# Dilated attention of a decoder layer: the two heads of a tile one after the other, or together on halves of the array

## The chip, the core and the metric

One core of a Trainium2 chip runs the whole program. The metric is the device time of one execution in microseconds. The engines meant below are TensorE (PE, with its weight loads PEld), VectorE (DVE), ScalarE (ACT), GpSimd (POOL) and SyncE (SP), which issues the transfers. Each has its own queue, worked through in order; the kernel writes these queues by hand and ties them together by semaphores.

## What is computed

The reference is one step of a decoder layer for 512 prompt rows and 8 sample rows, width 1024: a half feed-forward layer, a mixer, a second half feed-forward layer, each between two norms. The mixer projects the normed rows once, to queries, keys and values of two attentions and to two gates:

```
u = pre_m(h);  [qA kA vA qB kB vB gA gB] = u @ w_in
oA = dilated sliding-window attention: 3 head groups with (window, dilation) =
     (128,1), (512,4), (2048,16), 4 heads each, ALiBi distance penalty; the three
     group outputs of each head slot are merged weighted by their softmax denominators
oB = stick-breaking attention, 8 heads, strictly causal
h = h + post_m(((sigmoid(gA) * (oA @ p_a)) + (sigmoid(gB) * (oB @ p_b))) @ w_o)
```

The change concerns oA for the prompt rows. Heads have 64 elements, so two heads lie on the 128 partitions of a tile of queries, keys or outputs: one on rows 0 to 63, one on rows 64 to 127.

## The kernel before

**Products.** Weights come as a stream of chunks of 1 MB, two slots each. A chunk in float32 is split into a rounded high part (ScalarE, `hi`, L517) and a remainder (VectorE, `lo`, L850 to L855), and a product is three matmuls (L1186 to L1188): high by high, high by low, low by high, on 128 x 260. An item (`u_item`, L1194) is one 128 x 260 block of output, 8 contraction steps, 24 matmuls, into one of four PSUM banks; `part` 0 and 1 are its two halves of 12 matmuls. A chunk has four items. `hi(n)` waits until the chunk two before it has been used, since they share a slot, and `lo(n)` waits for `hi(n)`.

**The stage around the change.** Dilated attention of the prompt runs in the middle of the projections: chunks QKV+9 to QKV+14, 24 items or 48 halves, are TensorE's filler between the pieces of attention. Item j lies in chunk QKV+9+j//4 and in bank j%4; `project_out` (L639) on ScalarE copies it out of its bank.

Attention has 16 steps u. A step is one residue r of the query positions modulo 4 and one head (`r, hd = divmod(u, AH)`), 128 queries. Its scores against 768 keys are one wide matmul (512 keys, group 1) and two narrow ones (128 keys each, groups 2 and 3): `a_scores`, L1327 to L1337, into the banks `s1` and `s2`. These matmuls contract over 64 rows; queries are read at every fourth element, in the narrow ones keys too. In float32 each call is two passes in the trace. VectorE adds the distance penalty into `sc` (L1019), takes the maximum (L1021) and negates it (L1023); ScalarE makes the exponential and the row sum (L687); VectorE scales by the reciprocal (L1028, L1030). TensorE turns the 768 columns by six transposes (`a_turn`, L1360), four into the bank `tb`, two into the upper half of `s2`; ScalarE copies the four (L715), VectorE the two (L1059) to `p_t`. Six matmuls by values (`a_apply`, L1372) sum into 64 partitions of the bank `ob`, on 64 columns of the array. ScalarE rounds the result (L693), VectorE takes the remainder (L1037).

**Order.** TensorE's step (L1376 to L1392) is: one half item, the scores of step u+1, two half items, the transposes of step u, the values of step u-1. ScalarE's (L705 to L720) is: the rounding of u-2, the exponential of u+1, items to copy out, the copy of the transposes, and `hi` where the last item of a chunk fell in this step. VectorE's (L1042 to L1059) is: scaling of u, remainder of u-2, bias and maximum of u+1, `lo`, the copy of the transposes. The `lo` of VectorE's step u belongs to the items of step u-1 (`m2_pieces(u - 1)`), the `hi` of ScalarE's step u to the items of step u (`m2_pieces(u)`). Before the loop, during chunk QKV+8, the scores of step 0 are made, and ScalarE's `hi(QKV + 10)` comes behind the first exponential.

`turn_v` and `turn_v_samples` (L1305, L1321) transpose the values for use as weights, `place_v` (L987) copies them out. The stick-breaking attention follows and already takes the two heads of a tile together: `b_scores` (L1403) on rows 0 to 63 and 64 to 127, into `s1` and `s2`, `b_apply` (L1423) into partitions 0 to 63 and 64 to 127 of `ob`.

Of the kernel before, what the change touches and what calls it, by code (L numbers as in the profile page):

```python
# [27 lines left out]
P = 128  # L28
D = 1024
KD = D // P  # L30
SEQ = 512
# [47 lines left out]
def step_program(nc, w_stream, x_t, gains_in, b_rows, consts, sample_bias, ka_cache, va_cache1,  # L79
# [51 lines left out]
    sc = mix("sc", [P, 2, 768])  # L131
    p_t = mix("p_t", [P, 2, 768])
# [52 lines left out]
    with ctx:  # L185
# [26 lines left out]
        a_scored = sem("a_scored")  # L212
# [5 lines left out]
        a_pt_act = sem("a_pt_act")  # L218
        a_pt_dve = sem("a_pt_dve")
# [111 lines left out]
        def m2_pieces(u):  # L331


            return [j // 2 for j in range(3 * u, 3 * u + 3) if j % 2]
# [3 lines left out]
        def _(sp):  # L338
# [119 lines left out]
            sp.wait_ge(a_biased, AH * 4 * 3)  # L458
# [55 lines left out]
        def _(act):  # L514
# [166 lines left out]
            def a_where(u):  # L681
                r, hd = divmod(u, AH)
                return r, hd // 2, 64 * (hd % 2)

            def a_expo(u):
                act.wait_ge(a_max, u + 1)
                act.activation(sc[:, u % 2, :], sc[:, u % 2, :], ACT.Exp, bias=stat[:, 2 + u % 2:3 + u % 2],  # L687
                               accum_out=stat[:, 4 + u % 2:5 + u % 2]).then_inc(a_exp, 1)

            def a_top(u):  # L690
                r, t, po = a_where(u)
                act.wait_ge(a_out, u + 1)
                act.activation(oa_hi[po:po + 64, t, r:SEQ:4], ob[po:po + 64, 0:P], ACT.Copy).then_inc(a_hi, 1)  # L693
# [11 lines left out]
            for u in range(16):  # L705
                if u >= 2:
                    a_top(u - 2)
                if u + 1 < 16:
                    a_expo(u + 1)
                for j in m2_pieces(u):  # L710
                    project_out(9 + j // 4, j % 4)
                act.wait_ge(a_turned, u + 1)
                if u >= 2:
                    act.wait_ge(a_out, u - 1)
                act.activation(p_t[:, u % 2, 0:512], tb[:], ACT.Copy).then_inc(a_pt_act, 1)  # L715
                for j in m2_pieces(u):
# [4 lines left out]
            a_top(14)  # L721
            a_top(15)

# [121 lines left out]
        def _(dve):  # L845
# [163 lines left out]
            def a_bias(u):  # L1009

                r, hd = divmod(u, AH)
                x = sc[:, u % 2, :]
                dve.wait_ge(a_scored, u + 1)
                if u >= 2:
                    dve.wait_ge(a_turned, u - 1)
                for g, (dst, src, dist) in enumerate(((x[:, 0:512], s1[:], dist1[:, 3 - r:515 - r]),
                                                      (x[:, 512:640], s2[:, 0:P], dist2[:]),
                                                      (x[:, 640:768], s2[:, P:2 * P], dist3[:]))):
                    dve.scalar_tensor_tensor(dst, dist, -slope(g, hd), src, ALU.mult, ALU.add).then_inc(a_biased, 1)  # L1019
                drain()  # L1020
                dve.tensor_reduce(stat[:, u % 2:u % 2 + 1], x, AX.X, ALU.max)  # L1021
                drain()
                dve.tensor_scalar(stat[:, 2 + u % 2:3 + u % 2], stat[:, u % 2:u % 2 + 1], -1.0, None,  # L1023
                                  ALU.mult).then_inc(a_max, 1)

            def a_norm(u):
                dve.wait_ge(a_exp, u + 1)
                dve.reciprocal(stat[:, 6 + u % 2:7 + u % 2], stat[:, 4 + u % 2:5 + u % 2])  # L1028
                drain()
                dve.tensor_scalar(sc[:, u % 2, :], sc[:, u % 2, :], stat[:, 6 + u % 2:7 + u % 2], None,  # L1030
                                  ALU.mult).then_inc(a_prob, 1)

            def a_low(u):
                r, hd = divmod(u, AH)
                t, po = hd // 2, 64 * (hd % 2)
                dve.wait_ge(a_hi, u + 1)
                dve.tensor_tensor(oa_lo[po:po + 64, t, r:SEQ:4], ob[po:po + 64, 0:P],  # L1037
                                  oa_hi[po:po + 64, t, r:SEQ:4].bitcast(F32), ALU.subtract).then_inc(a_lo, 1)

            a_bias(0)  # L1040
            lo(QKV + 10)
            for u in range(16):  # L1042
                a_norm(u)
                if u == 0:
                    place_v(2)
                    place_v_samples(2)
                if u >= 2:
                    a_low(u - 2)
                if u + 1 < 16:
                    a_bias(u + 1)  # L1050
                if u == 13:
                    place_v(3)
                for j in m2_pieces(u - 1) if u else []:
                    if j % 4 == 3:
                        lo(QKV + 9 + j // 4 + 2)
                dve.wait_ge(a_turned, u + 1)
                if u >= 2:
                    dve.wait_ge(a_out, u - 1)
                dve.tensor_copy(p_t[:, u % 2, 512:768], s2[:, 256:512]).then_inc(a_pt_dve, 1)  # L1059
            a_low(14)  # L1060
# [673 lines left out]
```

## Time and profile before

| what | before |
|---|---|
| median of 3 runs | 1338.21 us (1337.44 to 1342.02) |
| profiled execution | 1344.6 us |
| its span, first to last instruction | 1342.8 us |
| mean granted TensorE clock in the span | 0.983 |
| busy: TensorE, its weight loads, VectorE, ScalarE | 1292.7, 1246.3, 598.1, 401.9 us |
| memory traffic | 91 GB/s over the span |

A row of the timeline gives the start, the time until the last instruction of the row ended, the engine, the line, the operation, output and inputs, the shape, and how many; in square brackets stands the idle time of the engine before it and what ended it. Matmuls overlap in the pipeline, so what a matmul costs in a stream is the distance between starts, not its duration. Of a granted clock, 1.00 is 2.4 GHz and 0.50 is 1.2 GHz. A trace can lack a few matmul records.

### The profile page before, as it was taken

Reading aid. Unit: us, or ns where it says so; the run is one execution under the profiler, and the core shown is the slowest. Engines: PE = TensorE matmul, PEld = TensorE weight load, DVE = VectorE, ACT = ScalarE, POOL = GpSimd, SP = SyncE. Lnnn points to the kernel's source line nnn. Section 1 sums busy time; section 2 is a strip of 40 time slices with the busy share of each in tenths; the row PEclk is TensorE's granted clock in tenths of the full one; section 3 lists DMA queues with packets and bytes.
Section 4 is the critical chain, followed back from the end, with each engine's and each line's share of the span. In section 5 each row is a group of like instructions: output and inputs, shape, how many; then the busy total and the mean of one; then the engine's idle time right before and its main releaser. Section 6 shows DMA issues by size and latency. Waiting matters only on the chain.

```text
span 1342.8 us, 24585 instructions
## 1 busy us (share of the span) xinstructions
PE 1292.7 (96%) x10532; PEld 1246.3 (93%) x10532; DVE 598.1 (45%) x934; ACT 401.9 (30%) x660; POOL 4.9 (0%) x31
## 2 busy tenths in 40 slices
PE   7999999999998999999999978999899999999996
PEld 6999999999997999888888877999899999999996
DVE  6343434332348322454467722576644343342335
ACT  6222221212215332333345532244522222222221
POOL 0000000000000000000000000000000000000000
PEclk9999999999999999899999988999999999999998
DMA  5222222222222232111121256421132222222211
GB/s 192 67 91 94 94 94 94 94 87 87 87 87 77 95 125 79 58 36 75 48 95 39 89 167 192 160 95 63 42 117 94 94 94 89 81 78 107 92 56 64
DMA packets 30217, 123.13 MB, mean 92 GB/s; under 512 B 4442, under 2 KB 12658, under 8 KB 18418
## 3 DMA queue, kind: packets, MB, share of 16 engines
q1 hardware_dynamic: 30146, 122.09, 26.6%
q8 instruction: 56, 0.92, 0.3%
q14 instruction: 15, 0.12, 0.0%
HBM read 115.39 MB, written 6.67 MB: 91 GB/s over the span
## 4 chain that ended last, share of the span: by engine, by line
PE 90%; DVE 5%; ACT 2%; DMA 1%; issue 1%; DVEq 1%; SPq 0%; POOL 0%; POOLq 0%; ACTq 0%
PE bank L1186 27%; PE bank L1187 26%; PE bank L1188 26%; PE bank L1211 2%; PE bank L1372 2%; PE bank L1334 1%; DVE w_lo L854 1%; PE bank L1413 1%; PE bank L1360 1%; PE bank L1420 1%; PE bank L1430 1%; DVEq L848 1%; DVE f L895 1%; ACT w_hi L517 1%; DVE rinv L891 1%
## 5 line engine op out<-in xcount | busy, mean ns | idle before, releaser
L1186 PE MATMUL bank<-u_hi,w_hi 128*128 128x260 f32 x2144 | 619.9, 289 | 14.4 <-DVE u_lo L883 11.1
L1188 PE MATMUL bank<-u_hi,w_lo 128*128 128x260 f32 x2144 | 609.5, 284 | 0.0
L1187 PE MATMUL bank<-u_lo,w_hi 128*128 128x260 f32 x2144 | 609.4, 284 | 0.0
L1186 PEld LDWEIGHTS bank<-u_hi,w_hi 128*128 128x128 f32 x2144 | 407.9, 190 | 31.3 <-issue 25.2
L1187 PEld LDWEIGHTS bank<-u_lo,w_hi 128*128 128x128 f32 x2144 | 408.0, 190 | 0.1
L1188 PEld LDWEIGHTS bank<-u_hi,w_lo 128*128 128x128 f32 x2144 | 408.1, 190 | 0.0
L517 ACT ACTIVATE w_hi<-raw 128x2048 fp32r<-128x2048 f32 x87 | 166.4, 1913 | 324.7 <-PE bank L1188 324.7
L854 DVE TENSOR_TENSOR w_lo<-raw,w_hi 128x2048 fp32r<-128x2048 f32 x51 | 116.8, 2290 | 229.0 <-ACT w_hi L517 212.4
L1186 PE MATMUL bank<-hid_hi,w_hi 128*128 128x260 f32 x704 | 199.4, 283 | 0.0
L1187 PE MATMUL bank<-hid_lo,w_hi 128*128 128x260 f32 x704 | 199.0, 283 | 0.0
L1188 PE MATMUL bank<-hid_hi,w_lo 128*128 128x260 f32 x704 | 198.8, 282 | 0.0
L955 DVE TENSOR_TENSOR w_lo<-raw,w_hi 128x2048 fp32r<-128x2048 f32 x22 | 50.4, 2292 | 200.1 <-ACT w_hi L517 187.0
L1186 PEld LDWEIGHTS bank<-hid_hi,w_hi 128*128 128x128 f32 x704 | 132.6, 188 | 0.1
L1187 PEld LDWEIGHTS bank<-hid_lo,w_hi 128*128 128x128 f32 x704 | 132.3, 188 | 0.1
L1188 PEld LDWEIGHTS bank<-hid_hi,w_lo 128*128 128x128 f32 x704 | 132.3, 188 | 0.0
L610 ACT ACTIVATE sg<-bank 128x260 f32<-128x260 f32 x88 | 34.1, 388 | 178.0 <-PE bank L1188 178.0
L961 DVE TENSOR_TENSOR tmp<-sg,bank 128x260 f32<-128x260 f32 x88 | 37.1, 422 | 56.4 <-PE bank L1188 56.4
L969 DVE TENSOR_TENSOR w_lo<-raw,w_hi 128x2048 fp32r<-128x2048 f32 x22 | 50.4, 2292 | 10.2 <-ACT w_hi L517 10.2
L967 DVE TENSOR_TENSOR hid_lo<-tmp,hid_hi 128x260 f32 x88 | 37.8, 430 | 13.3 <-issue 3.8
L571 ACT ACTIVATE sqa<-bank 128x260 f32<-128x260 f32 x48 | 18.6, 388 | 83.8 <-PE bank L1188 83.7
L907 DVE TENSOR_SCALAR f<-bank,gain 128x260 f32<-128x260 f32 x48 | 23.3, 486 | 40.4 <-ACT sqa L571 39.8
L687 ACT ACTIVATE sc<-sc,stat 128x768 f32<-128x768 f32 x16 | 15.0, 938 | 80.2 <-DVE stat L1023 80.2
(174 smaller groups left out, 1127.1 us busy)
## 6 DMA issues: line engine op xcount, KB each, us to landing
raw<-w_stream SPq DMA_DIRECT2D x90, 1024.0 KB, 4.9
raw<-w_stream SPq DMA_DIRECT2D x8, 768.0 KB, 4.3
h<-x_t SPq DMA_DIRECT2D x8, 260.0 KB, 6.3
y_t<-h SPq DMA_DIRECT2D x8, 260.0 KB, 2.5
block<-kb_pool SPq DMA_DIRECT2D x8, 256.0 KB, 3.6
ring<-kb_pool SPq DMA_DIRECT2D x8, 256.0 KB, 3.2
ring<-vb_pool SPq DMA_DIRECT2D x8, 256.0 KB, 4.1
block<-vb_pool SPq DMA_DIRECT2D x8, 256.0 KB, 3.0
```

What stands on the lines that cost most here:

```text
L517: act.activation(w_hi[:, slot, :], raw[:, slot, :], ACT.Copy).then_inc(hi_made, 1)
L610: act.activation(sg[:, b, :], out_of(b), ACT.Silu).then_inc(read[b], 1)
L854: dve.tensor_tensor(w_lo[:, slot, :], raw[:, slot, :], w_hi[:, slot, :].bitcast(F32), ALU.subtract).then_inc(lo_made, 1)
L955: dve.tensor_tensor(w_lo[:, 0, :], raw[:, 0, :], w_hi[:, 0, :].bitcast(F32), ALU.subtract).then_inc(lo_made, 1)
L961: dve.tensor_tensor(x, sg[:, b, :], out_of(b), ALU.mult).then_inc(read[b], 1)
L967: dve.tensor_tensor(low, x, top.bitcast(F32), ALU.subtract).then_inc(hid_made, 1)
L969: dve.tensor_tensor(w_lo[:, 1, :], raw[:, 1, :], w_hi[:, 1, :].bitcast(F32), ALU.subtract).then_inc(lo_made, 1)
L1186: pe.matmul(out_of(b), w, hi_x, start=first, stop=False)
L1187: pe.matmul(out_of(b), w, lo_x, start=False, stop=False)
L1188: return pe.matmul(out_of(b), v, hi_x, start=False, stop=last)
L1211: pe.matmul(sum_pre[g][:, 0:TG], ones[:], sqh[t % 4], start=t == 0, stop=t == KD - 1).then_inc(h_summed, 1)
L1372: mm = pe.matmul(ob[po:po + 64, 0:P], v_a[:, blk, col:col + DH], p_t[:, u % 2, n * P:(n + 1) * P], start=n == 0, stop=n == 5)
```

## The change

A tile v (8 of them) is now a residue and a pair of heads. `sc` becomes two buffers of both heads, `p_t` moves to the place of `sqa`. The scores of a tile are issued as wide ones for both heads on the two row halves, into `s1` and `s2`, and later the narrow ones into the first 256 columns of the same banks, once VectorE has read the wide ones. The 12 transposes go through the bank `tb` in three rounds of four, each copied out by ScalarE. Values go for both heads on the two column halves, into the partitions of `ob`. Maximum, negation, reciprocal, rounding and remainder are made for both heads at once; exponential and scaling stay one per head. `m2_pieces` is gone: `hi` and `lo` both stand at the end of the tile that holds the last item of a chunk. `lo(GA + 1)`, before behind the loop, is now in it. Cut to its core:

```diff
-    sc = mix("sc", [P, 2, 768])
-    p_t = mix("p_t", [P, 2, 768])
+    sc = [mix("sc0", [P, 2, 768]), mix("sc1", [P, 2, 768])]
+    p_t = Placed(nc, sqa_at)("p_t", [P, 2, 768])
...
+        def a_pair(v):
+            return divmod(v, 2)
...
-            sp.wait_ge(a_biased, AH * 4 * 3)
+            sp.wait_ge(a_biased, 32)
...
+            def a_expo(v):
+                act.wait_ge(a_max, v + 1)
+                for half in range(2):
+                    x = sc[v % 2][:, half, :]
+                    act.activation(x, x, ACT.Exp, bias=stat[:, 2 + half:3 + half],
+                                   accum_out=stat[:, 4 + half:5 + half]).then_inc(a_exp, 1)
+            def a_turned_out(v, part):
+                act.wait_ge(a_turned, 3 * v + part + 1)
+                if v and part == 0:
+                    act.wait_ge(a_out, v)
+                dst = p_t[:, :, :].rearrange("p a b -> p (a b)")
+                act.activation(dst[:, part * 512:(part + 1) * 512], tb[:], ACT.Copy).then_inc(a_pt, 1)
...
+            def later_out(j):
+                project_out(9 + j // 4, j % 4)
...
+            for v in range(8):
+                a_turned_out(v, 0)
+                later_out(3 * v)
+                a_turned_out(v, 1)
+                a_turned_out(v, 2)
+                later_out(3 * v + 1)
+                if v < 7:
+                    a_expo(v + 1)
+                a_top(v)
+                later_out(3 * v + 2)
+                for j in range(3 * v, 3 * v + 3):
                     if j % 4 == 3:
                         hi(QKV + 9 + j // 4 + 2)
-                if u == 8:
+                if v == 4:
                     spread_q(qz_b, q_b, 4, R_QKV + 11)
...
+            def a_narrow_bias(v):
+                r, t = a_pair(v)
+                dve.wait_ge(a_narrow, v + 1)
+                for half in range(2):
+                    for g, dist in ((1, dist2), (2, dist3)):
+                        step = dve.scalar_tensor_tensor(sc[v % 2][:, half, 384 + g * P:512 + g * P], dist[:],
+                                                        -slope(g, 2 * t + half),
+                                                        (s1, s2)[half][:, (g - 1) * P:g * P], ALU.mult, ALU.add)
+                    step.then_inc(a_biased, 1)
                 drain()
+                dve.tensor_reduce(stat[:, 0:2], sc[v % 2][:], AX.X, ALU.max)
...
+            def a_norm(v):
+                dve.wait_ge(a_exp, 2 * v + 2)
+                dve.reciprocal(stat[:, 6:8], stat[:, 4:6])
                 drain()
+                for half in range(2):
+                    x = sc[v % 2][:, half, :]
+                    dve.tensor_scalar(x, x, stat[:, 6 + half:7 + half], None, ALU.mult).then_inc(a_prob, 1)
...
+            a_wide_bias(0)
+            a_narrow_bias(0)
             lo(QKV + 10)
+            for v in range(8):
+                a_norm(v)
+                if v == 0:
                     place_v(2)
                     place_v_samples(2)
+                if v < 7:
+                    a_wide_bias(v + 1)
+                    a_narrow_bias(v + 1)
+                a_low(v)
+                if v == 6:
                     place_v(3)
+                for j in range(3 * v, 3 * v + 3):
                     if j % 4 == 3:
                         lo(QKV + 9 + j // 4 + 2)
...
+            def a_scores_wide(v):
+                r, t = a_pair(v)
+                if v:
+                    pe.wait_ge(a_biased, 4 * v)
+                for half in range(2):
+                    rows = slice(64 * half, 64 * half + 64)
+                    pe.matmul((s1, s2)[half][:], q_a[rows, t, r:SEQ:4], k_a[rows, t, 0:SEQ], start=True,
+                              stop=True).then_inc(a_wide, 1)
+            def a_scores_narrow(v):
+                r, t = a_pair(v)
+                pe.wait_ge(a_biased, 4 * v + 2)
+                for g in range(1, 3):
+                    for half in range(2):
+                        rows = slice(64 * half, 64 * half + 64)
+                        mm = pe.matmul((s1, s2)[half][:, (g - 1) * P:g * P], q_a[rows, 2 * g + t, r:SEQ:4],
+                                       k_a[rows, 2 * g + t, r:SEQ:4], start=True, stop=True)
+                mm.then_inc(a_narrow, 1)
...
-                        a_scores(0)
+                        a_scores_wide(0)
+                    if b == 3 and c == 8:
+                        a_scores_narrow(0)
+            def a_turn(v, part):
+                if part == 0:
+                    pe.wait_ge(v_placed, 9 + 2 * (v == 7))
+                pe.wait_ge(a_prob, 2 * v + (1, 2, 2)[part])
+                pe.wait_ge(a_pt, 3 * v + part)
+                for n in range(4):
+                    half, col = divmod(4 * part + n, 6)
+                    mm = pe.transpose(tb[:, n * P:(n + 1) * P], sc[v % 2][:, half, col * P:(col + 1) * P], ident[:])
                 mm.then_inc(a_turned, 1)
+            def a_apply(v):
+                r, t = a_pair(v)
+                pe.wait_ge(a_pt, 3 * v + 3)
+                pe.wait_ge(a_lo, v)
                 for n in range(6):
                     g, blk = (0, n) if n < 4 else (n - 3, r)
+                    for half in range(2):
+                        col = g * 256 + (2 * t + half) * DH
+                        mm = pe.matmul(ob[64 * half:64 * half + 64, 0:P], v_a[:, blk, col:col + DH],
+                                       p_t[:, half, n * P:(n + 1) * P], start=n == 0, stop=n == 5)
                 mm.then_inc(a_out, 1)
+            def later_half(x):
+                j, part = divmod(x, 2)
...
+            for v in range(8):
+                later_half(6 * v)
+                if v == 0:
+                    turn_v(2)
+                    later_half(1)
+                    turn_v_samples(2)
+                    later_half(2)
+                a_turn(v, 0)
+                if v < 7:
+                    a_scores_wide(v + 1)
+                later_half(6 * v + (1 if v else 3))
+                a_turn(v, 1)
+                later_half(6 * v + (2 if v else 4))
+                a_turn(v, 2)
+                if v < 7:
+                    a_scores_narrow(v + 1)
+                if v:
+                    later_half(6 * v + 3)
+                    later_half(6 * v + 4)
+                    a_apply(v)
+                later_half(6 * v + 5)
+                if v == 0:
+                    a_apply(v)
+                if v == 6:
+                    turn_v(3)
```

## Rows read from the trace of the kernel before

**Rows 1.** View of stretches: us, busy time (instructions) by engine, granted clock, DMA share, GB/s

```profile
529.23:687.15 157.92, 154.71 (x1027) 138.24 (x1026) 74.15 (x154) 54.15 (x105) 0.00 (x0) 0.97 0.17 58
545.97:556.21 10.24, 10.24 (x41) 8.76 (x40) 3.25 (x8) 3.07 (x7) 0.00 (x0) 0.50 0.11 40
556.21:687.15 130.94, 130.09 (x897) 116.67 (x895) 62.05 (x130) 46.16 (x92) 0.00 (x0) 1.00 0.15 53
```

**Rows 2.** Timeline of TensorE, one step of the dilated attention

```profile
591.82 0.82 PE L1360 MATMUL bank<-ident,sc 128*128 128x128 f32 x6
592.57 1.52 PE L1372 MATMUL bank<-p_t,v_a 128*64 128x128 f32 x12
594.02 0.39 PE L1186 MATMUL bank<-u_hi,w_hi 128*128 128x260 f32 x1
...
595.65 1.25 PE L1334 MATMUL bank<-k_a,q_a 64*128 64x512 f32 x2
596.74 0.62 PE L1335 MATMUL bank<-k_a,q_a 64*128 64x128 f32 x2
...
597.75 0.39 PE L1186 MATMUL bank<-u_hi,w_hi 128*128 128x260 f32 x1
...
600.62 0.28 PE L1188 MATMUL bank<-u_hi,w_lo 128*128 128x260 f32 x1
600.74 0.82 PE L1360 MATMUL bank<-ident,sc 128*128 128x128 f32 x6
```

**Rows 3.** Timeline of TensorE, scores and values of the stick-breaking attention

```profile
700.57 1.13 PE L1413 MATMUL bank<-k_b,q_b 64*128 64x512 f32 x4
701.63 0.39 PE L1186 MATMUL bank<-u_hi,w_hi 128*128 128x260 f32 x1
...
755.77 1.09 PE L1430 MATMUL bank<-w_t,v_b 128*64 128x128 f32 x16
756.79 0.33 PE L1420 MATMUL bank<-ident,beta 128*128 128x128 f32 x1
```

**Rows 4.** Timeline of all engines ahead of the loop's first transposes

```profile
537.15 1.90 ACT L517 ACTIVATE w_hi<-raw 128x2048 fp32r<-128x2048 f32 x1
539.08 2.29 DVE L854 TENSOR_TENSOR w_lo<-raw,w_hi 128x2048 fp32r<-128x2048 f32 x1 [5.20 <-ACT w_hi L517]
...
541.29 0.15 DVE L1028 RECIPROCAL stat<-stat 128x1 f32<-128x1 f32 x1
...
541.52 0.62 DVE L1030 TENSOR_SCALAR sc<-sc,stat 128x768 f32<-128x768 f32 x1
...
544.79 0.85 PE L1360 MATMUL bank<-ident,sc 128*128 128x128 f32 x6 [1.62 <-DVE sc L1019]
```

**Rows 5.** Groups by line and shape, 529.2 to 687.15: busy us, mean ns, idle before

```profile
L1021 DVE TENSOR_REDUCE stat<-sc 128x1 f32<-128x768 f32 x16 | 15.3, 954 | 1.5
L687 ACT ACTIVATE sc<-sc,stat 128x768 f32<-128x768 f32 x16 | 15.0, 938 | 80.2 <-DVE stat L1023 80.2
...
L1019 DVE SCALAR_TENSOR_TENSOR sc<-dist,bank 128x512 f32<-128x512 f32 x16 | 11.0, 687 | 38.8 <-PE bank L1336 38.8
...
L715 ACT ACTIVATE p_t<-bank 128x512 f32<-128x512 f32 x16 | 9.6, 599 | 1.1 <-PE bank L1360 0.8
...
L1019 DVE SCALAR_TENSOR_TENSOR sc<-dist,bank 128x128 f32<-128x128 f32 x32 | 7.6, 279 | 0.0
...
L653 ACT ACTIVATE k_b<-bank 128x260 f32<-128x260 f32 x8 | 2.8, 377 | 0.0
```

**Rows 6.** View of stretches: two stops of TensorE in later stages, and what follows each

```profile
810.10:814.50 4.40, 0.00 (x1) 0.03 (x1) 1.61 (x1) 2.72 (x4) 0.00 (x0) 0.74 0.96 274
814.50:819.03 4.53, 4.53 (x44) 3.82 (x45) 0.69 (x1) 0.00 (x0) 0.00 (x0) 0.50 0.92 271
948.45:950.67 2.22, 0.00 (x0) 0.00 (x0) 2.15 (x4) 0.61 (x3) 0.00 (x0) 1.00 0.31 129
950.67:954.00 3.33, 3.33 (x15) 2.92 (x16) 1.33 (x3) 2.37 (x7) 0.00 (x0) 1.00 0.01 2
```

More of the change, by code:

```diff
@@ L1007, in _, with a_wide_bias @@
             dve.wait_ge(mix_in, 64)
[L1009 to L1019, printed above, removed]
+            def a_wide_bias(v):
+                r, t = a_pair(v)
+                if v >= 2:
+                    dve.wait_ge(a_turned, 3 * (v - 1))
+                for half in range(2):
+                    dve.wait_ge(a_wide, 2 * v + half + 1)
+                    dve.scalar_tensor_tensor(sc[v % 2][:, half, 0:512], dist1[:, 3 - r:515 - r],
+                                             -slope(0, 2 * t + half), (s1, s2)[half][:], ALU.mult,
+                                             ALU.add).then_inc(a_biased, 1)
@@ L1041, in _, with a_low @@
+            def a_low(v):
+                r, t = a_pair(v)
+                dve.wait_ge(a_hi, v + 1)
+                dve.tensor_tensor(oa_lo[:, t, r:SEQ:4], ob[:, 0:P], oa_hi[:, t, r:SEQ:4].bitcast(F32),
+                                  ALU.subtract).then_inc(a_lo, 1)
+            a_wide_bias(0)
+            a_narrow_bias(0)
             lo(QKV + 10)
-            for u in range(16):
-                a_norm(u)
-                if u == 0:
+            for v in range(8):
+                a_norm(v)
+                if v == 0:
@@ L1369, in a_apply @@
+            def a_apply(v):
+                r, t = a_pair(v)
+                pe.wait_ge(a_pt, 3 * v + 3)
+                pe.wait_ge(a_lo, v)
                 for n in range(6):
                     g, blk = (0, n) if n < 4 else (n - 3, r)
-                    col = g * 256 + hd * DH
-                    mm = pe.matmul(ob[po:po + 64, 0:P], v_a[:, blk, col:col + DH], p_t[:, u % 2, n * P:(n + 1) * P],
-                                   start=n == 0, stop=n == 5)
+                    for half in range(2):
+                        col = g * 256 + (2 * t + half) * DH
+                        mm = pe.matmul(ob[64 * half:64 * half + 64, 0:P], v_a[:, blk, col:col + DH],
+                                       p_t[:, half, n * P:(n + 1) * P], start=n == 0, stop=n == 5)
@@ L1374, in a_apply @@
                 mm.then_inc(a_out, 1)
[L1376 to L1393 removed]
+            def later_half(x):
+                j, part = divmod(x, 2)
+                if j % 4 == 0 and part == 0:
+                    pe.wait_ge(lo_made, QKV + 9 + j // 4 + 1)
+                u_item((QKV + 9 + j // 4) % 2, j % 4, R_QKV + 9 + j // 4, part=part)
```

119 lines of the change are left out of this document (12 added, 107 removed).

## Prediction, made before the changed kernel ran

> **What bounds the kernel now.** I read the page's shares of busy time first: TensorE is busy nearly throughout, the others less than half, so what counts is how long its queue takes and where it stops. Then I cut out the stage that the change touches with the view of stretches. From the first dilated score to the first stick-breaking score it lasts 157.92 us, of which TensorE is busy 154.71 [rows 1]; the 3.21 us between are its stops. One part of the stage, 10.24 us, ran at half clock: 41 matmuls, 4.0 per us, against 897 in 130.94 us, 6.9 per us, at full clock [rows 1]. So a microsecond at half clock loses 0.42 us of work, and that part lost 4.3 us.
>
> Next the timeline of one step, one head of one tile [rows 2]. It starts with the six transposes at 591.82 and ends with the next ones at 600.74: 8.92 us, and TensorE has no stop in it. By differences of starts: transposes 0.75, value matmuls 1.45, 12 products 1.63, wide scores 1.09, narrow scores 1.01, 24 products 2.99. The 36 products are projections for the later stages, put there as filler. VectorE and ScalarE work beside this and are not the bound: their busy times in the stage are 74.15 and 54.15 us [rows 1]. So 4.30 us of each step are attention on TensorE, and shortening that shortens the stage as long as TensorE doesn't wait.
>
> **The change, part by part.** *Values.* The stick-breaking stage already issues both heads of a tile on the two column halves. There 16 passes take 1.02 us (755.77 to 756.79) [rows 3]. A tile needs 24: 1.53, against 2 x 1.45 now.
>
> *Scores.* The same stage has both heads on the two row halves: four passes of 512 columns take 1.06 us, 700.57 to 701.63 [rows 3], as long as one head's two passes take here. I take 1.09 for a tile's wide scores, in place of 2.18. The narrow ones read queries and keys at every fourth element, and no row of before shows that on two halves at once. Bounds: 1.01 for both heads (side by side) and 2.02 (in turn). I take 1.01, since both halves read their own partitions, as in the contiguous rows.
>
> *Transposes.* Still 12 in a tile, 1.50 us. *Products.* 72 at 0.12, 8.6, and what it costs to go into and out of half-array work: the 12 products between values and scores take 1.63 where 12 x 0.12 is 1.44, so 0.2 a block, three blocks a tile, and a little behind each round: 9.3.
>
> *Sum for a tile without waits*: 9.3 + 1.5 + 1.09 + 1.01 + 1.53 = 14.4 against 17.84. Eight tiles save **27.5 us**; 19.4 if the narrow scores go in turn.
>
> *Edits that cost nothing.* The copies through one bank take about 0.6 us each [rows 5] (ScalarE takes over the third from VectorE) and have 12 products, 1.5 us, as cover between rounds. The new wait of the narrow scores for the wide biases (2 x 0.69) [rows 5] has two product runs and two rounds, some 4 us. If that cover went, each would show its excess. ScalarE and VectorE do fewer, larger instructions. SP's queue: no transfer is added, and its wait for all biases names the same event; weight loads are asked for a tile or more before they are read.
>
> *What is moved, and is not free.* The weight rounding: ScalarE's high copy (1.90 us) and VectorE's low part, behind which VectorE's next instruction started 2.21 us after it (539.08 to 541.29) [rows 4]. Before, the low part in VectorE's loop belongs to the high copy of the step before, so it is ready. Now both stand in the same tile. The high copy is queued on ScalarE behind reading the tile's last item, which TensorE finishes in the tile's last product run; VectorE waits for it, and **queued behind that wait is the next tile's scaling of probabilities**, for which the next tile's first round of transposes waits. Between them TensorE has one run of 12 products. The trace of before has this once, ahead of the loop: VectorE idle 5.20 us before the low part, with the scaling right behind it [rows 4].
>
> The stop: from the start of the tile's last product 0.28 until it ends (its row's duration) [rows 2], 0.38 item read [rows 5], 1.90 high, 2.21 low, 0.23 reciprocal, 0.62 scaling of the first half, some 0.1 of handovers: 5.7. TensorE covers 1.5. Stop 4.2 us. It comes behind tiles 1, 2, 3, 5 and 6, which hold items 3, 7, 11, 15 and 19 (tile 7 has no next round): **21.0 us**.
>
> *The start of the loop.* The sample transposes of values now stand before the third product run and wait for a copy that VectorE does behind scaling the first tile. From the end of the narrow scores: four narrow biases with their drain 1.0, maximum over 1536 (twice 0.95 at most; 1.8), negation 0.2, two exponentials 1.9, high 1.9, low 2.2, reciprocal and scaling 1.4, a copy of 512 columns 0.7, as a wide bias [rows 4, 5]: 11.1. TensorE has two product runs and eight transposes, 3.8. Stop 7.3 (before: the stops of the 3.21). *Tile 0 to 1*: here the values come last but one, so bias, maximum, exponentials and scaling, 6.3, have 4.7 of TensorE's work beside them: 1.6. In later tiles 7.5 us lie beside the same chain, and it is covered. Stops together 29.9.
>
> *The clock.* What a stop does to it: after 4.40 us without a matmul the granted clock was 0.50 for 4.53 us of work; after a stop of 2.22 us it stayed at 1.00 [rows 6]. The two half-clock stretches here are 10.24 us, in this stage behind stops that were shorter (the last 1.62) [rows 1, 4], and 4.53, behind a stop as long as mine. Bounds for each of the six long stops: 0 and 10.24 x 0.42 = 4.3. I take the row with the stop of like length: 4.53 x 0.42 = 1.9, six times 11.4.
>
> The Trainium skill, "TensorE: Matmul & The Clock Gate", section "Why this matters for your kernels", speaks against this change: it warns that longer idle gaps between bursts of matmuls bring the clock back to half. By that rule each of the six stops costs, and the sum below stands; by the row of 2.22 us alone none would, and the sum would be 11.4 us less (rival A).
>
> **The sum.** 157.9 - 27.5 - 3.2 (old stops) - 4.3 (old half clock) + 29.9 + 11.4 = 164.2, so +6.3 us. All that follows hangs on the end of this stage and moves with it. The profiled execution took 1344.6 us, 1342.8 of it span, 0.5% above the median of the runs, 1338.21; I put the difference on the median: **1344.5 us**. About 0.3%, 4.0 us, is what a measurement of this kernel can tell from no change, so the bounds are 1334.2 and 1342.2.
>
> **Rivals.** *A, on the other side: the stops come, but TensorE keeps its clock.* Place: the stretch behind each stop. Price: the 11.4 us go, -5.1, 1333.1 us. It decides where the six half-clock stretches together cost under 1.1 us: 6.3 - 11.4 + 1.1 is -4.0, the bound. For: the clock held over 2.22 us [rows 6]. Against: 4.40 us, longer by 0.2 than mine, lost it.
>
> *B: the half clock lasts as it did in this stage.* 10.24 us behind each stop instead of 4.53: 25.8 for 11.4, +20.7, 1358.9 us. For: it is the same mix of matmuls [rows 1]. Against: the new scores fill both row halves, where the old filled one; and the long stretch may be due to them.
> The same page of the Trainium skill, "TensorE: Matmul & The Clock Gate", Part 4 on PE-mode transpose, says that transposes do not count as busy in the same way; by that the rounds behind each stop would draw the half clock out, as in B. No row here shows it.
>
> *C: the strided row halves don't run side by side*, so the change does not do what it says for the narrow scores: 8 x 1.01 more, +14.4, 1352.6 us. For: strided reads already set the pace of those passes. Against: the contiguous pairs [rows 3].
>
> *D: VectorE is not held*, because the high copy comes early enough. Then 21.0 and most of the clock's price go: about 1314 us. Nothing in the order of the queues speaks for it.
>
> **How the numbers follow.** Forecast 0.62, its own range 1339 to 1350; a quarter of it lies under 1342.2. A 0.12, two thirds of it faster; B 0.11; C 0.08; D and the rest 0.07, half of it faster. Slower: 0.47 + 0.11 + 0.08 = 0.66. Faster: 0.08 + 0.04 = 0.12. Same: the rest, 0.22. The range reaches to A's time and to B's: 1333 to 1359.
>
> **What would show it.** Right: TensorE waiting for VectorE's scaling at the first round of tiles 2, 3, 4, 6 and 7, about 4 us each; VectorE's low parts waiting for ScalarE's high copies there; stretches of granted clock 0.50 behind; value matmuls of a tile in about 1.5 us, wide scores in about 1.1. Wrong on the size of the saving: narrow scores of about 2 us a tile. The prediction falls if the loop's stops sum to under 15 us, or if the clock stays at 1.00 through them.

## The result, and the profile after

| what | after | before, same session |
|---|---|---|
| median | 1351.5 us (4 runs, 1350.6 to 1353.78) | 1339.08 us (4 runs, 1337.44 to 1342.02) |
| ratio to before | 1.0093, interval 1.0070 to 1.0115 | |
| profiled execution (that of before is the one profiled ahead of the prediction) | 1351.48 us, span 1349.7 | 1344.6 us, span 1342.8 |
| mean granted clock in the span | 0.973 | 0.983 |

The changed kernel is slower by 0.9%, 12.4 us on the medians. The forecast was 1344.5 us, slower, with a range of 1333 to 1359.

First the stage, cut as in [rows 1], from the first dilated score to the first stick-breaking score. The view of stretches of the changed kernel, columns as there; its first line is the stage, the others are stops of TensorE and stretches at half clock:

```profile
526.28:691.72 165.44, 136.59 (x1028) 119.02 (x1027) 62.82 (x108) 57.40 (x107) 0.00 (x0) 0.90 0.15 53
535.89:542.93 7.04, 0.00 (x1) 0.01 (x2) 4.17 (x6) 2.76 (x4) 0.00 (x0) 0.82 0.13 28
540.44:547.27 6.83, 4.34 (x20) 3.93 (x22) 3.37 (x7) 0.27 (x1) 0.00 (x0) 0.50 0.65 230
558.12:559.94 1.82, 0.00 (x1) 0.04 (x1) 1.17 (x4) 0.75 (x4) 0.00 (x0) 1.00 0.00 0
560.92:564.33 3.41, 3.41 (x13) 2.08 (x12) 1.29 (x2) 0.28 (x1) 0.00 (x0) 0.50 0.00 0
576.13:580.12 3.99, 0.00 (x0) 0.03 (x1) 3.09 (x4) 0.79 (x1) 0.00 (x0) 1.00 0.00 0
581.40:584.81 3.41, 3.41 (x16) 2.55 (x12) 1.28 (x2) 0.00 (x0) 0.00 (x0) 0.50 0.59 250
617.01:620.99 3.98, 0.00 (x0) 0.03 (x1) 3.09 (x4) 0.78 (x1) 0.00 (x0) 0.74 0.29 118
618.95:625.77 6.82, 4.78 (x16) 2.99 (x17) 3.68 (x6) 0.60 (x1) 0.00 (x0) 0.50 0.45 154
```

The stage went from 157.92 us [rows 1] to 165.44. TensorE is busy 136.59 us of it, against 154.71, so the attention did become cheaper; but 28.85 us are stops of TensorE, against 3.21. There are seven: the 7.04 and 1.82 us above, 3.99 and 3.98 above, and three more at 596.24, 652.09 and 672.96 of 3.98, 3.99 and 4.04. The granted clock falls to 0.50 for a while at the end of each stop or shortly behind it. TensorE's work in the seven half-clock stretches is 27.8 us (3.4 to 5.1 each), and by the 0.42 of the forecast that is a loss of 11.7 us.

Next, what a stop waits for. The timeline of all engines around the one at 576.13; in square brackets the idle time before an instruction:

```profile
574.73 0.39 ACT L652 ACTIVATE q_b<-bank 128x260 f32<-128x260 f32 x1 [0.96 <-PE bank L1197]
575.02 1.90 ACT L516 ACTIVATE w_hi<-raw 128x2048 fp32r<-128x2048 f32 x1
575.85 0.28 PE L1197 MATMUL bank<-u_hi,w_lo 128*128 128x260 f32 x1
576.95 2.29 DVE L860 TENSOR_TENSOR w_lo<-raw,w_hi 128x2048 fp32r<-128x2048 f32 x1 [2.76 <-ACT w_hi L516]
579.16 0.16 DVE L1043 RECIPROCAL stat<-stat 128x2 f32<-128x2 f32 x1
579.40 1.15 DVE L1047 TENSOR_SCALAR sc<-sc,stat 128x768 f32<-128x768 f32 x2
580.12 0.63 PE L1376 MATMUL bank<-ident,sc 128*128 128x128 f32 x4 [3.99 <-issue]
```

ScalarE reads the tile's last item and then rounds the weights (L516). VectorE has nothing else to do from 574.19 on and stands 2.76 us at the low part (L860), which needs that rounding. The reciprocal and the scaling of the next tile are queued behind it, and the next tile's first transposes can't start before the first half of the scaling is done, about 0.62 us after 579.40. The row of the transposes gives "issue" as releaser, that is, none; their start, 0.1 us behind the half scaling, points to the scaling, and run 4 names it.

A tile in a stretch without a stop, the timeline of TensorE, to be read by differences of starts as [rows 2]:

```profile
638.00 1.25 PE L1340 MATMUL bank<-k_a,q_a 64*128 64x512 f32 x4
639.19 0.39 PE L1195 MATMUL bank<-u_hi,w_hi 128*128 128x260 f32 x1
...
643.15 1.30 PE L1349 MATMUL bank<-k_a,q_a 64*128 64x128 f32 x8
644.38 0.39 PE L1195 MATMUL bank<-u_hi,w_hi 128*128 128x260 f32 x1
...
647.48 1.53 PE L1387 MATMUL bank<-p_t,v_a 128*64 128x128 f32 x24
648.94 0.39 PE L1195 MATMUL bank<-u_hi,w_hi 128*128 128x260 f32 x1
```

For both heads the wide scores take 1.19 us, the narrow ones 1.23, the values 1.46; one head took 1.09, 1.01 and 1.45 in the kernel before. So both halves of the array do run side by side, the strided narrow scores too.

Last the work of the other engines, groups by line and shape in the stage, beside [rows 5]:

```profile
L684 ACT ACTIVATE sc<-sc,stat 128x768 f32<-128x768 f32 x16 | 14.8, 929 | 12.3 <-DVE stat L1039 12.3
L693 ACT ACTIVATE p_t<-bank 128x512 f32<-128x512 f32 x24 | 14.3, 598 | 44.4 <-PE bank L1376 44.1
L1037 DVE TENSOR_REDUCE stat<-sc 128x2 f32<-128x1536 f32 x8 | 14.0, 1754 | 0.7
```

The exponentials and maxima cost no more than before, and ScalarE has eight copies of 0.6 us more. Nothing here is a new bound.

### The profile page after: what moved, and what is told of

Its sections match the earlier page's. It is cut to its first block, busy times and chain, and to the rows that moved or that the text cites. A ratio compares the mean times of both kernels' runs of the same rounds, so it can differ in the third digit from the quotient of the medians.

```text
span 1349.7 us, 24452 instructions
## 1 busy us (share of the span) xinstructions
PE 1271.6 (94%) x10532; PEld 1225.2 (91%) x10532; DVE 585.9 (43%) x886; ACT 404.5 (30%) x660; POOL 4.9 (0%) x31
## 4 chain that ended last, share of the span: by engine, by line
PE 88%; DVE 5%; issue 3%; ACT 2%; DMA 1%; SPq 1%; DVEq 1%; POOL 0%; POOLq 0%; ACTq 0%
PE bank L1195 27%; PE bank L1196 26%; PE bank L1197 26%; PE bank L1220 2%; PE bank L1376 1%; PE bank L1340 1%; PE bank L1441 1%; PE bank L1387 1%; DVE w_lo L860 1%; PE bank L1448 1%; PE bank L1349 1%; PE bank L1458 1%; DVEq L854 1%; DVE f L901 1%; ACT w_hi L516 1%
## 5 line engine op out<-in xcount | busy, mean ns | idle before, releaser
L1195 PE MATMUL bank<-u_hi,w_hi 128*128 128x260 f32 x2144 | 622.5, 290 | 15.8 <-DVE u_lo L889 12.5
L516 ACT ACTIVATE w_hi<-raw 128x2048 fp32r<-128x2048 f32 x87 | 166.3, 1911 | 324.2 <-PE bank L1197 324.1
L860 DVE TENSOR_TENSOR w_lo<-raw,w_hi 128x2048 fp32r<-128x2048 f32 x51 | 116.9, 2292 | 242.0 <-ACT w_hi L516 225.5
L1195 PE MATMUL bank<-m_hi,w_hi 128*128 128x260 f32 x128 | 36.6, 286 | 1.2 <-DVE f L913 1.2
```

What stands on the lines that cost most here:

```text
L516: act.activation(w_hi[:, slot, :], raw[:, slot, :], ACT.Copy).then_inc(hi_made, 1)
L860: dve.tensor_tensor(w_lo[:, slot, :], raw[:, slot, :], w_hi[:, slot, :].bitcast(F32), ALU.subtract).then_inc(lo_made, 1)
L1195: pe.matmul(out_of(b), w, hi_x, start=first, stop=False)
```

## The experiments

**Theory:** the pairing saves what it was meant to on TensorE, and the time is lost to the order of VectorE's queue, where the low part now stands in the same tile as the rounding that it needs, and to the clock behind each stop. **Rivals:** the pairing itself makes the stops, since two heads' scores hang on one longer chain; the clock is no cost of its own; the halves don't overlap. The runs came in three groups, and each group measured the kernel before anew: medians 1341.15 us (19 runs; for runs 1, 4, 5 and before_again), 1340.4 (9; for runs 2, 6 and 7) and 1338.88 (11; for the rest of run 3).

**1. The low part one tile later (lo_late).** Everything else is the changed kernel.

```diff
             for v in range(8):
                 a_norm(v)
+                for j in range(max(3 * v - 3, 0), 3 * v):
+                    if j % 4 == 3:
+                        lo(QKV + 9 + j // 4 + 2)
...
-                for j in range(3 * v, 3 * v + 3):
-                    if j % 4 == 3:
-                        lo(QKV + 9 + j // 4 + 2)
+            lo(GA + 1)
```

> Edit: in the tile loop VectorE makes the low part of a weight chunk one place later, behind the next tile's scaling of probabilities, so that scaling no longer stands behind the wait for ScalarE's high copy. Theory (the order of the low part makes the stops): the five stops of 3.98 to 4.04 us at the first round of tiles 2, 3, 4, 6 and 7 go (20.0 us), and with them the half clock behind them (20.1 us of work at half clock, times 0.42: 8.4 us); about 1323 us, faster than before by 1.2%. Rival (the scaling is late for another reason, or the low part now holds up the wide biases and with them the narrow scores): the stops come back at the narrow scores or at the first round, 1345 us or more.

Measured: 1322.24 us (4 runs), 0.9856 of before, interval 0.9808 to 0.9905: faster than both kernels. The stage in the view of stretches, and VectorE's queue where the stop at 576 was:

```profile
526.75:662.89 136.14, 126.95 (x1027) 113.35 (x1026) 62.40 (x108) 56.90 (x107) 0.00 (x0) 0.96 0.19 65
```

```profile
574.54 0.16 DVE L1043 RECIPROCAL stat<-stat 128x2 f32<-128x2 f32 x1
574.77 1.15 DVE L1047 TENSOR_SCALAR sc<-sc,stat 128x768 f32<-128x768 f32 x2
577.40 2.29 DVE L860 TENSOR_TENSOR w_lo<-raw,w_hi 128x2048 fp32r<-128x2048 f32 x1 [1.47 <-ACT w_hi L516]
```

VectorE still waits for the rounding, 1.47 us, but the scaling now stands ahead of that wait. The five stops of 4 us are gone, and with them their half clock; the stage is 29.3 us shorter than that of the changed kernel. The stops at the start (7.03 us) and at tile 1 (1.83) are left, each with its half clock.

A whole tile without a stop and at full clock, from its first round of transposes to the next tile's (timeline of TensorE), takes 14.38 us:

```profile
590.78 0.60 PE L1377 MATMUL bank<-ident,sc 128*128 128x128 f32 x4
...
605.16 0.60 PE L1377 MATMUL bank<-ident,sc 128*128 128x128 f32 x4
```

**2. The kernel before with the low part at once (before_lo_now).** The reverse: heads one by one, only VectorE's order changed. It tells the order from the pairing.

```diff
-                for j in m2_pieces(u - 1) if u else []:
+                for j in m2_pieces(u):
...
-            lo(GA + 1)
```

> The kernel before, with VectorE's low half placed in the same step as ScalarE's high half, as the changed kernel has it, and heads still taken one by one. Queue theory (the stops come of the order high half, low half, scaling on VectorE, not of the pairing): new stops of TensorE of about 2 us in five or six of the steps, no half clock or little, stage about 10 us longer, 1350 us (1.007). Rival (the stops come of the pairing: two heads' scores wait for one chain): no new stops, 1341 us (1.000).

Measured: 1370.68 us (4 runs), 1.0199 of before, interval 1.0165 to 1.0233. View of stretches, the stage, a first stop with what follows it, a later one with what follows; then the timeline at the first stop:

```profile
529.50:710.90 181.40, 165.84 (x1027) 147.91 (x1026) 76.60 (x155) 54.54 (x105) 0.00 (x0) 0.90 0.15 52
...
569.22:571.37 2.15, 0.00 (x1) 0.03 (x1) 2.08 (x3) 0.00 (x0) 0.00 (x0) 1.00 0.00 0
573.54:576.95 3.41, 3.41 (x16) 3.41 (x17) 2.19 (x5) 1.01 (x2) 0.00 (x0) 0.50 0.41 171
...
621.49:623.90 2.41, 0.01 (x2) 0.03 (x1) 2.33 (x4) 0.00 (x0) 0.00 (x0) 1.00 0.00 0
624.74:631.56 6.82, 6.82 (x29) 6.27 (x29) 2.25 (x6) 1.30 (x3) 0.00 (x0) 0.50 0.34 141
```

```profile
568.60 2.29 DVE L854 TENSOR_TENSOR w_lo<-raw,w_hi 128x2048 fp32r<-128x2048 f32 x1 [3.79 <-ACT w_hi L517]
...
570.81 0.42 DVE L1059 COPY p_t<-bank 128x256 f32<-128x256 f32 x1
...
571.37 1.22 PE L1333 MATMUL bank<-k_a,q_a 64*128 64x512 f32 x2 [2.15 <-DVE p_t L1059]
```

The stops come without any pairing: five of 2.14 to 2.42 us, at the scores, as the queue theory had it. Here it is VectorE's copy of transposes that stands behind the low part, and the scores wait for the bank that it empties. My price of 10 us was far too low: the stage is 27.5 us longer than the 153.86 of run 3, and the median came out 20 us above the 1350 expected. The stops themselves make 12.4 us of that (15.56 us without work of TensorE, against 3.21). I had left the half clock out: it came behind each of the five stops, 27.3 us of it, and once for 10.24 us at the loop's start, as in [rows 1]. By 0.42 that is 15.8 us.

Runs 1 and 2 with the two kernels make a square (stage in us, median in us; for before, the stage of three of its four executions, see run 3):

| | low part a step later | low part at once |
|---|---|---|
| heads one by one | 153.86, 1338.88 to 1341.15 (before) | 181.40, 1370.68 |
| heads together | 136.14, 1322.24 | 165.44, 1351.5 (after) |

Pairing alone is worth 16 to 18 us in the stage in either column; the order of VectorE's queue costs 27.5 to 29.3 in either row. The 181.40 holds the 10.24 us at half clock at the loop's start, which run 3 finds in one of four executions of before, where it costs 4.1 us; without it the right column gives 12 us for pairing and the upper row 23.5 for the order. Either way the order costs more than pairing saves. The change made both moves.

**3. Both kernels again (before_again, before_third, before_fourth, after_again).** Both are unchanged, to see how far a profiled execution stands for the others.

> No edit: the kernel before once more, to see another execution of it. The profile of before took 5.5 us more than the median of its runs, and the stage between the first dilated and the first stick-breaking score differs between the two profiles by 7.5 us only, while the medians differ by 12.4. Theory (the granted clock varies between executions of before): the half-clock stretch behind the start of the loop, 10.24 us long in the first profile, is shorter here, and the stage lasts 153 to 155 us. Rival (the difference lies outside the stage): the stage again lasts 157.9 us and the start of the program or the sample part is shorter by about 5 us.

> The kernel before, unchanged. Theory (the 10.24 us stretch at half clock ahead of the first dilated scores comes in some executions and not in others, and the executions differ by it): the stage takes either about 157.9 us with such a stretch or about 153.9 without one, and the stops of 0.75, 1.61 and 0.85 us are there either way. Rival (the two executions differ by something else in the stage): a stage between the two, or one of 157.9 with no half clock.

> The kernel before once more, unchanged: the same two cases, 157.9 us with the stretch or 153.9 without. If it never comes again, the profiled execution of before was the rare one.

> The changed kernel, unchanged. Theory (its half clock follows from its own seven stops and so comes in each execution): the stage takes 165 us within 2 us, the seven stops sum to 28.9, half clock of 25 to 30 us in the stage; median 1351 us, 10 to 12 us above before. Rival (its half clock varies from one execution to another as that of before does): a stage of 161 us or less.

Measured: 1340.14, 1336.57 and 1337.61 us for before; 1350.04 us (6 runs) for after, 1.0072 of before, interval 1.0045 to 1.0100. The stage of before_again and of before_third in the view of stretches (before_fourth has 153.87 us at clock 1.00):

```profile
524.97:678.83 153.86, 150.65 (x1028) 135.06 (x1027) 74.13 (x154) 53.93 (x105) 0.00 (x0) 1.00 0.17 59
```

```profile
526.20:680.06 153.86, 150.64 (x1027) 135.07 (x1026) 74.14 (x154) 53.80 (x105) 0.00 (x0) 1.00 0.17 59
```

And that of after_again:

```profile
526.18:690.74 164.56, 135.68 (x1028) 118.23 (x1027) 62.81 (x108) 57.35 (x107) 0.00 (x0) 0.91 0.15 54
```

The 10.24 us at half clock, on which the forecast took back 4.3 us, are in one of four profiled executions of before. In the other three the stops are the same (0.75, 1.61 or 1.62, 0.85 us) and the clock is 1.00 throughout, and the stage is 4.06 us shorter. The changed kernel had its half clock in both of its profiles, behind the same seven stops.

**4. TensorE kept at work in the stops (fill_stops).** Matmuls whose results nothing reads are put where the seven stops were: 15 at the start, 3 ahead of tile 1's transposes, 8 ahead of those of tiles 2, 3, 4, 6 and 7. The fills wait until their bank has been read; the rest of the kernel is unchanged.

```diff
+            def fill(n, bank_t):
+                for t in range(n):
+                    pe.matmul(bank_t[:, 0:TG], ones[:], h[:, t % KD, tg(0)], start=True, stop=True)
...
+                    pe.wait_ge(a_pt, 3 * v)
+                    fill({1: 3, 2: 8, 3: 8, 4: 8, 6: 8, 7: 8}.get(v, 0), tb)
...
+                    pe.wait_ge(a_biased, 4)
+                    fill(15, s1)
```

> Edit: dummy matmuls of ones by h (128 x 260, float32) stand ahead of the waits in which TensorE stops: 15 at the start of the loop, 3 in tile 1, 8 each in tiles 2, 3, 4, 6 and 7; nothing else changes, and their results are overwritten. Theory (each stop also costs by the half clock behind it): the waits end when they did, the granted clock stays at 1.00 through the stage, and the 27.8 us of work done at half clock, times 0.42, come back: 11.7 us, about 1340 us. Rival (the half clock costs nothing here, since the chain of VectorE and ScalarE sets the pace): no difference, 1351 us, with clock 1.00.

Measured: 1340.09 us (10 runs), 0.9996 of before, interval 0.9975 to 1.0016. The stage in the view of stretches, and the timeline at one of the filled stops (8 matmuls in float32, 16 passes):

```profile
526.93:680.02 153.09, 149.96 (x1143) 132.22 (x1143) 62.71 (x108) 57.32 (x107) 0.00 (x0) 1.00 0.17 58
```

```profile
573.19 3.67 PE L1371 MATMUL bank<-h,ones 128*128 128x260 f32 x16
577.30 0.66 PE L1382 MATMUL bank<-ident,sc 128*128 128x128 f32 x4 [0.44 <-DVE sc L1047]
```

The clock is 1.00 throughout, and the stage is 12.35 us shorter than that of the changed kernel although each wait is as long as it was: from the start of the last product ahead of a stop to the start of what follows the wait, it is 7.32 us at the start, 2.07 at tile 1 and 4.22 to 4.27 at the other five, against 7.32, 2.11 and 4.27 to 4.32 in the changed kernel. So the half clock is a cost of its own, 12.35 us in the stage (11.5 against the second profile of the changed kernel), and 10 to 11.4 between medians of different groups. With 0.44 us left of the wait the profile also names its releaser: VectorE's scaling (L1047).

**5. The other low part, in tile 0 (lo_start).** The changed kernel with one call moved.

```diff
-            lo(QKV + 10)
             for v in range(8):
...
                     place_v_samples(2)
+                    lo(QKV + 10)
```

> Edit: only the low part ahead of the loop moves, behind the first tile's scaling and the copies of values. Theory: the stop of 7.04 us at the start loses the high copy and the low part, 1.9 + 2.2, so it is about 3 us; about 1347 us. Rival (what is moved into tile 0 comes back in the wait of tile 1's scores or scaling, 1.82 us now): the stop of tile 1 grows by 2 to 4 us and the time stays at 1350 us or more.

Measured: 1348.58 us (10 runs), 1.0052 of before, interval 1.0029 to 1.0074. The stage, and the stop at the start:

```profile
526.37:687.38 161.01, 136.14 (x1027) 118.70 (x1026) 62.70 (x108) 57.35 (x107) 0.00 (x0) 0.90 0.16 55
535.98:539.01 3.03, 0.00 (x0) 0.00 (x0) 1.96 (x5) 2.76 (x4) 0.00 (x0) 1.00 0.00 0
```

The first stop falls from 7.04 to 3.03 us, the others stay. So 4.0 us of the start are the same mistake once more; the other 3.0 are taken to be the chain of bias, maximum, exponential and scaling itself, which run 7 shortens.

**6. Value matmuls of one head, then of the other (values_in_turn).** On the kernel of run 1.

```diff
-                for n in range(6):
-                    g, blk = (0, n) if n < 4 else (n - 3, r)
-                    for half in range(2):
+                for half in range(2):
+                    for n in range(6):
+                        g, blk = (0, n) if n < 4 else (n - 3, r)
```

> lo_late, but the value products of a tile issue the matmuls of one head and then those of the other, instead of the two column halves in turn. Theory of the pairing (two column halves run at once only when their matmuls stand next to each other in TensorE's queue): the values of a tile take about 2.9 us instead of 1.46, eight tiles by 1.45 are 11.6 us on TensorE, which is the bound of the loop, so about 1334 us (0.995 of the kernel before, 1.009 of lo_late). Rival (the saving of the values lies beside other work, or halves overlap in any order): 1322 us.

Measured: 1325.91 us (4 runs), 0.9902 of before, interval 0.9872 to 0.9931. The values of a tile take 1.46 us in lo_late, as in the changed kernel's tile shown with the result. In the timeline of values_in_turn:

```profile
632.39 2.46 PE L1388 MATMUL bank<-p_t,v_a 128*64 128x128 f32 x24
634.77 0.39 PE L1196 MATMUL bank<-u_hi,w_hi 128*128 128x260 f32 x1
```

Two stretches of the same length within these values, then the stage of values_in_turn and its stop at tile 1, in the view of stretches:

```profile
632.98:633.20 0.22, 0.22 (x4) 0.22 (x3) 0.00 (x0) 0.22 (x1) 0.00 (x0) 1.00 0.00 0
633.42:633.64 0.22, 0.22 (x7) 0.22 (x7) 0.00 (x0) 0.22 (x2) 0.00 (x0) 1.00 0.00 0
```

```profile
527.45:668.55 141.10, 132.84 (x1028) 120.08 (x1027) 62.40 (x108) 57.61 (x107) 0.00 (x0) 0.98 0.18 63
...
560.15:561.05 0.90, 0.00 (x0) 0.03 (x1) 0.82 (x4) 0.00 (x0) 0.00 (x0) 1.00 0.00 0
```

This lies between both expectations. On the medians alone it is not told from run 1 (the intervals 0.9872 to 0.9931 and 0.9808 to 0.9905 overlap); the stages differ clearly. The values take 2.38 us a tile instead of 1.46; I had expected 2.9, that of two heads apart. The order of issue was all that changed, so it makes the difference. But two blocks that touch only where one ends and the other begins would take about 2.8 us by [rows 2] (an estimate: twice 1.45, less one pass of 0.12). The view shows why it is less: in the middle of the values about twice as many passes are under way, 7 against 4, and 634.02 to 634.24 again has 4. So the second head's passes began while three or four of the first head's 12 were still to come; the records don't name the head, this is read from their density. The Trainium skill, "TensorE: Matmul & The Clock Gate", Part 3 on packing small matmuls, says that matmuls start and end strictly in the order issued. By these rows they don't quite, and the measurement decides.

Eight times 0.92 is 7.4 us. Of these the stage shows 4.96: the longer values of tile 0 cover half of tile 1's stop (0.90 us for 1.83), and no half clock follows that one, which gives back 0.9 and about 3.4 x 0.42 = 1.4.

**7. What is left of the stops (both_lo, early_start).** Run 1 with the low part that stood ahead of the loop now behind the bias of tile 1 (both_lo). Then, on top of that, the wide scores of tile 0 one item earlier, its exponential ahead of ScalarE's reading of the chunk's last item, and the narrow scores of tile 1 ahead of tile 0's third run of products (early_start). Of early_start's edit, the part on TensorE:

```diff
-                    if b == 2 and c == 8:
+                    if b == 1 and c == 8:
                         pe.wait_ge(read[3], R_QKV + 6)
                         a_scores_wide(0)
-                    if b == 3 and c == 8:
+                    if b == 2 and c == 8:
                         a_scores_narrow(0)
...
+                if v == 0:
+                    a_scores_narrow(1)
...
-                if v < 7:
+                if 0 < v < 7:
                     a_scores_narrow(v + 1)
```

> The changed kernel with the loop's low halves one tile later (as in lo_late, 1322.2 us) and, in tile 0, VectorE's low half of the 11th chunk behind the narrow bias of tile 1. Queue theory (TensorE's stop at the stage's start is VectorE standing at that low half, which waits for ScalarE's high half): the start's stop falls from 7.04 to about 3.0 us as in lo_start, the stop of tile 1 stays at 1.8 to 2.0, the half clock behind the start shortens, the stage takes about 131 us instead of 136.15 and the kernel about 1317 us (0.982 of the kernel before). Rival (the start waits for something else as soon as the loop runs faster, or what the start gains tile 1 loses): stage 135 to 136, 1321 us or more.

> both_lo, and in tile 0 the wide scores one item earlier, its exponential ahead of ScalarE's reading of the item, and the narrow scores of tile 1 ahead of tile 0's third run of products. Queue theory (what is left are chains score, bias, exponential, turn at the start of tiles 0 and 1 with too little TensorE work ahead of them): the start's stop 0.7 us or less, tile 1's about 0.2, tile 7's about 0.8 as before, no half clock in the stage, stage 126 to 128 us, 1312 to 1314 us (0.979). Rival (the exponential now holds up ScalarE's reading of the item, so that the products wait instead): a stop of 2 us or more stays, half clock behind it, 1317 us.

Measured: both_lo 1318.93 us (5 runs), 0.9833 of before, interval 0.9812 to 0.9855; early_start 1311.83 us (5 runs), 0.9779, interval 0.9761 to 0.9797. Stretches of both_lo (the stage, the stop at the start, what follows it, the stop at tile 1), then of early_start (the stage, the stop at the start):

```profile
527.87:659.65 131.78, 126.56 (x1028) 113.14 (x1027) 62.32 (x108) 56.87 (x107) 0.00 (x0) 0.97 0.20 67
537.48:540.52 3.04, 0.00 (x1) 0.00 (x1) 1.97 (x5) 2.76 (x4) 0.00 (x0) 1.00 0.00 0
541.55:544.96 3.41, 3.41 (x15) 2.33 (x13) 0.00 (x0) 0.88 (x2) 0.00 (x0) 0.50 0.00 0
555.32:557.17 1.85, 0.00 (x0) 0.03 (x1) 1.67 (x5) 0.79 (x4) 0.00 (x0) 1.00 0.35 53
```

```profile
524.81:652.63 127.82, 126.59 (x1051) 114.03 (x1051) 62.83 (x109) 57.58 (x109) 0.00 (x0) 1.00 0.22 75
534.90:535.71 0.81, 0.00 (x1) 0.00 (x1) 0.21 (x2) 0.81 (x4) 0.00 (x0) 1.00 0.00 0
```

The queue theory held for both: stage 131.78 (131 was expected) and 127.82 (126 to 128). Two of its small stops were missed: 0.81 us at the start, where 0.7 or less was expected, and 0.33 at tile 7, where 0.8 was. In early_start no half clock is left in the stage, and the stop of 0.81 us is the only one above 0.33; its stage even holds one item more than the others, since it begins an item earlier. It is the best version found, 2.2% under the kernel before and 2.9% under the changed one (1311.83 against 1351.5).

## Why the prediction was right, and where it was not

- **The saving on TensorE**, forecast 27.5 us: 27 to 28. The tile shown in run 1 takes 14.38 us, against 14.4 forecast and 17.84 before, which is 27.7 us in eight tiles. By the busy time, early_start has 126.59 us with 24 products too many (2.9 us), 123.7, against 150.65 for before without half clock: 26.9. That it fits so well is in part luck: wide scores are 0.10 and narrow ones 0.22 us longer than taken, values 0.07 shorter, together 0.25 a tile too little, and products with transposes are 0.3 shorter than the 10.8 taken for them. The choice of 1.01 for the narrow scores, from the contiguous pairs, was 1.23; "in turn" would have been 2.02.
- **The stops**, forecast 29.9 us: 28.85. The start 7.3 against 7.04, tile 0 to 1 1.6 against 1.82, the five behind tiles 1, 2, 3, 5 and 6 4.2 each against 3.98 to 4.04, all in the place named. Runs 1 and 2 show that the five come of the order of VectorE's queue, with pairing and without, and run 5 shows the same for 4.0 us of the first; the prediction put 4.1 there for the two weight parts.
- **The clock**, forecast 11.4 us behind six stops: 11.7 by the trace, behind seven; run 4 gives 12.35. The mechanism is right, the close sum partly luck: six stretches of 4.53 us were taken and seven of 4.0 on average came, the seventh behind the short stop at tile 1. The rule of the Trainium skill, "TensorE: Matmul & The Clock Gate", section "Why this matters for your kernels", that longer idle gaps bring the clock back to half, is borne out by the stops of 4 us and more. Here 1.82 us, and the five of 2.14 to 2.42 us in run 2, were enough too, and the measurement decides.
- **The stage**, forecast 164.2 us: 165.44, and 164.56 in the second profile.
- **The step that failed** is the last: "I put the difference on the median". The sum took back 4.3 us for the half clock of the profiled execution of before, which three of four executions don't have. Against their 153.86 us the same forecast of 164.2 is +10.3 us, and measured was +11.6 in the stage, +12.4 and +11.2 on the two pairs of medians. On the median of 1338.21 that gives 1348.5 instead of 1344.5; the medians of after were 1351.5 and 1350.04. The term was right for the one execution and wrong for the others. A hint stood in the table: the profiled execution was 0.5% above the median. Of the 7.0 us between 1344.5 and 1351.5 this step makes 4.1, the stage 1.2 (165.44 against 164.2) and the new median of before 0.9 (1339.08 against 1338.21); the other 0.8 lies outside the stage or between executions, and no run tells which.
- **Rivals.** A, the clock kept, fell: run 4 is what it would have been, 1340.09 us, 7.0 above A's 1333.1, as the measured time is 7.0 above the forecast. B fell: the half-clock stretches hold 3.4 to 5.1 us of work each, not 10.24. What was said beside B of transposes, that they would draw the half clock out, no run isolates. C fell: 1.23 us. D did not happen, but run 1 makes it, and its price was right: it took 30.5 us off the forecast, and run 1 takes 29.3 off the changed kernel, in the stage and on the medians alike. It lands at 1322 and not at 1314 because it was counted from a forecast that was 7 us low. Without the stops that are left in run 1 and their half clock, in run 7, it is 1311.83.

## What to carry to other kernels

When work is regrouped into larger steps, look at what each queue does between a wait and the next step's first instruction: a piece that was a step late on purpose, so that its input was ready, can come to stand in the same step as its producer, and all that is queued behind it waits too. Price a stop of TensorE by its length and by the half clock behind it, and if it can't be removed, unused matmuls in it gave back 11.5 to 12.35 us of the stage here. Before a term is taken from one profiled execution, see whether other executions have it.

## Not expected of the hardware

- Stops far shorter than those to which the forecast gave a half clock cost it too: 1.82 to 1.85 us behind tile 0, in all five traces that have this stop, and 2.14 to 2.42 in run 2, each followed by 3.4 us or more at 0.50. The stop of 2.22 us in [rows 6], ahead of full-array products, kept 1.00, and so did 0.90 us in run 6. What follows differs (scores and transposes here); that this is the reason was not tried.
- The same stops (0.75, 1.62, 0.85 us) of the same kernel were followed by 10.24 us at half clock in one execution and by none in three; in run 2's kernel they were followed by it too. What decides is open.
- Two heads' values issued one head after the other took 2.38 us, less than the 2.90 of two heads in separate steps: the halves overlapped for some four passes and not only for one where the blocks meet.
